# Decoder step: the order of rounding, squares and their sum ahead of the feed-forward

**Profile.** One profiled execution on the slowest core, in us unless ns is written; L12 is line 12 of the kernel. 1 busy time (PEld: TensorE's weight loads), 2 busy tenths in 40 slices (PEclk: granted clock), 3 DMA queues, 4 the chain that ended last, 5 costly groups with the idle time before them and its releaser, 6 DMA issues.

```text
span 895.7 us, 17164 instructions
## 1 busy us (share of the span) xinstructions
PE 836.5 (93%) x6402; PEld 779.7 (87%) x6402; DVE 579.1 (65%) x1266; ACT 455.2 (51%) x940; POOL 359.7 (40%) x330
## 2 busy tenths in 40 slices
PE   5889999899798999999998999999979999999996
PEld 4879887886598999999998998679759899999996
DVE  4558974765598877742535898466669887773342
ACT  4453543636656756543435344553685675654332
POOL 1312310423215655566653330124321566566552
PEclk9999999999899999999999999999999999999999
DMA  8565641386355565545547664129555556554532
GB/s 273 157 151 155 192 121 49 94 250 195 92 150 143 152 178 153 177 144 187 164 121 191 186 194 125 54 79 270 164 143 142 142 159 172 158 172 150 162 112 72
DMA packets 209661, 137.68 MB, mean 154 GB/s; under 512 B 23731, under 2 KB 202459, under 8 KB 209579
## 3 DMA queue, kind: packets, MB, share of 16 engines
q1 hardware_dynamic: 199904, 111.11, 44.1%
q0 software_dynamic: 8544, 22.85, 8.6%
q10 hardware_dynamic: 1131, 2.64, 0.8%
HBM read 131.13 MB, written 5.44 MB: 152 GB/s over the span
## 4 chain that ended last, share of the span: by engine, by line
PE 68%; DVE 10%; issue 9%; DMA 4%; ACT 3%; POOL 3%; DVEq 1%; POOLq 1%; SPq 0%; ACTq 0%
PE banks L1238 19%; PE banks L1239 18%; PE banks L1240 18%; DVE ring_r L1770 3%; DMA ring<-in_w_up 2%; PE banks L1233 2%; PE banks L1470 1%; PE banks L1370 1%; POOL XG L822 1%; DMA rawk<-in_cache_mem_k 1%; DVE phase_r L1688 1%; DVE phase L2041 1%; PE banks L1575 1%; POOL XG L810 1%; DVE XG L2018 1%
## 5 line engine op out<-in xcount | busy, mean ns | idle before, releaser
L1240 PE MATMUL banks<-mix_r,ring_r 128*128 128x288 f32 x960 | 285.5, 297 | 0.0
L1240 PEld LDWEIGHTS banks<-mix_r,ring_r 128*128 128x128 f32 x960 | 183.9, 192 | 0.0
L1238 PE MATMUL banks<-mix_r,ring_r 128*128 128x288 f32 x480 | 150.8, 314 | 13.9 <-DVE ring_r L1770 5.6
L875 POOL TENSOR_TENSOR ring_r<-ring,keysT_r 128x512 fp32r<-128x512 f32 (+2 forms) x36 | 100.1, 2780 | 109.2 <-ACT keysT_r L1118 101.9
L875 POOL TENSOR_TENSOR ring_r<-ring,vals_r 128x512 fp32r<-128x512 f32 (+2 forms) x32 | 88.6, 2769 | 95.9 <-ACT vals_r L1118 95.9
L1240 PE MATMUL banks<-phase_r,ring_r 128*128 128x288 f32 x416 | 122.6, 295 | 0.0
L1238 PEld LDWEIGHTS banks<-mix_r,ring_r 128*128 128x128 f32 x480 | 93.5, 195 | 20.7 <-issue 13.8
L1118 ACT CAST ring_r<-ring 128x1024 fp32r<-128x1024 f32 x60 | 62.4, 1046 | 92.5 <-DMA ring<-in_w_in 65.7
L1239 PE MATMUL banks<-XG_r,ring_r 128*128 128x288 f32 x352 | 105.9, 301 | 0.0
L2041 DVE SCALAR_TENSOR_TENSOR phase<-banks,fpar,phase 128x255 f32<-128x255 f32 (+1 forms) x160 | 76.8, 480 | 38.5 <-ACT phase L1174 31.7
L1239 PE MATMUL banks<-XG_r,vals_r 128*128 128x288 f32 x320 | 94.4, 295 | 0.0
(11 more groups left out here) (310 smaller groups left out, 2050.5 us busy)
## 6 DMA issues: line engine op xcount, KB each, us to landing
ring<-in_w_up SPq DMA_DIRECT2D x88, 512.0 KB, 5.2
ring<-in_w_in SPq DMA_DIRECT2D x36, 512.0 KB, 4.1
ring<-in_w_down SPq DMA_DIRECT2D x16, 1024.0 KB, 5.1
ring<-in_w_down SPq DMA_DIRECT2D x8, 768.0 KB, 4.9
rawk<-in_cache_k POOLq DMA_DIRECT2D x32, 128.0 KB, 2.9
vals<-in_cache_v POOLq DMA_DIRECT2D x32, 128.0 KB, 2.8
ring<-in_w_in SPq DMA_DIRECT2D x16, 256.0 KB, 3.9
rawk<-in_cache_mem_k POOLq DMA_DIRECT2D x16, 256.0 KB, 5.2
```

Source lines behind the costliest of these rows:

```text
L875: g_.tensor_tensor(lo[:, cols], both[:, cols], hi_part[:, cols].bitcast(F32), ALU.subtract).then_inc(w_lo_pool, 1)
L1238: mm(out_, hi_w, hi_x, start=start, stop=False)
L1240: return mm(out_, lo_w, hi_x, start=False, stop=stop)
```

**Timings so far.**

| | us |
|---|---|
| median of 3 runs | 898.45 (897.42 to 899.5) |
| the profiled execution | 898.09 |
| its span in the profile | 895.7 |
| busy in the span: TensorE matmul / VectorE / ScalarE | 836.5 / 579.1 / 455.2 |
| TensorE idle, 232 to 345 us, layer 0's feed-forward | 4.6 |

**Task.**

```python
def rmsnorm(x, g):
    xf = x.astype(jnp.float32)
    y = xf * lax.rsqrt(jnp.mean(xf * xf, axis=-1, keepdims=True) + EPS)
    return (y * g.astype(jnp.float32)).astype(x.dtype)

def conv_ffn(x, g, w_up_l, cw, w_down_l, prev):
    u = rmsnorm(x, g) @ w_up_l
    u, new = causal_dwconv(u, prev, cw)
    a, b = jnp.split(u, 2, axis=-1)
    return (jax.nn.silu(a) * b) @ w_down_l, new
...
    xp = xp + cross_attn(xp, g_xattn[l], w_xq[l], w_xo[l], mk, mv)
    f1, fs1 = conv_ffn(xp, g_ffn[l], w_up[l], ffn_conv_w[l], w_down[l], ...)
```

**Change tried.** VectorE makes the low part of tile m - 1 right behind the residual sum of tile m. The squares leave that loop: ScalarE squares all 8 tiles in a new step "xo_squares" behind the last tile, each into a tile of its own (8 instead of 4, in memory that the later buffers yab use), after the small instruction that loads the table of the reciprocal square root; VectorE adds them there, behind its "rest" of "up" 2. The two low parts 6 and 7 are no longer made behind the norm. TensorE makes the early products of tiles 0 to 3 ahead of the matmul that sums the squares, where it made those of tile 0, and those of tiles 4 to 7 behind it.

```diff
@@ layer_schedule @@
     for m in range(8):
         a("D", "xo", m)
     a("op", "rest", "up", 2, l)
+    a("op", "xo_squares")
     a("D", "ssq", 2)
     a("op", "round", "up", 3, l)
     a("op", "up_split")
@@ buffers @@
-        xo_sq = ph(4, N)
+        at_sq = used[0]
+        xo_sq = ph(KT_D, N)
+        used[0] = at_sq
         yab = [[ph(N), ph(N)] for _ in range(2)]
         sil = [ph(N) for _ in range(2)]
+        used[0] = at_sq + KT_D * N
@@ ScalarE @@
-                    ac(xo_sq[:, m % 4], X[:, m], ACT.Square).then_inc(s["xo_square"], 1)
                     c = par_col(R_FFN, l, m)
                     ac(xu_hi[:, m], X[:, m], ACT.Identity, scale=par[:, c:c + 1]).then_inc(s["xu_hi"], 1)
-                    if m == KT_D - 1:
-                        ac(small[:, 48:49], eps, ACT.Abs_reciprocal_sqrt)
+                elif step == "xo_squares":
+                    ac(small[:, 48:49], eps, ACT.Abs_reciprocal_sqrt)
+                    for k in range(KT_D):
+                        ac(xo_sq[:, k], X[:, k], ACT.Square).then_inc(s["xo_square"], 1)
@@ TensorE @@
                 elif step == "ssq":
                     if args[0] == 2:
-                        first_blocks(l, fill + 1, [0])
+                        first_blocks(l, fill + 1, range(0, KT_D // 2))
                     pe.wait_ge(s["sumsq"], 3 * l + args[0] + 1)
@@
                     if args == (0, 0):
-                        first_blocks(l, fill, range(1, KT_D))
+                        first_blocks(l, fill, range(KT_D // 2, KT_D))
@@ VectorE, residual @@
-                for k in ([m - 1] if m < KT_D - 1 else [m - 1, m]):
-                    if k > 0:
-                        dve.wait_ge(s["xo_square"], KT_D * l + k + 1)
-                        drain()
-                        last = v.tensor_tensor(acc[:], xo_sq[:, 0] if k == 1 else acc[:], xo_sq[:, k % 4], ALU.add)
-                        if k == KT_D - 1:
-                            last.then_inc(s["sumsq"], 1)
-                    if m == KT_D - 1:
-                        early_low(l, 0 if k == m - 1 else 1)
+                if m:
+                    early_low(l, m - 1)
                 if m == KT_D - 1:
-                    for k in range(2, 6):
-                        early_low(l, k)
+                    early_low(l, m)
@@ VectorE, steps @@
+                elif step == "xo_squares":
+                    for k in range(1, KT_D):
+                        dve.wait_ge(s["xo_square"], KT_D * l + k + 1)
+                        drain()
+                        last = v.tensor_tensor(acc[:], xo_sq[:, 0] if k == 1 else acc[:], xo_sq[:, k], ALU.add)
+                    last.then_inc(s["sumsq"], 1)
...
                 elif step == "up_split":
-                    early_low(l, 6)
-                    early_low(l, 7)
                     for n in range(KT_D + 1):
```

**Estimate beforehand.** VectorE's start on the normalised tiles was taken to bound the kernel: 0.45 us later in each of two layers, a little taken back by layout and timing, plus 0.8 us, giving 899.2 us, range 896.9 to 901.0.

**After the run.** The kernel now needs 0.55% more time.

| | before | after |
|---|---|---|
| median of 20 runs, us | 897.68 (894.42 to 905.69) | 902.52 (898.32 to 910.11) |
| ratio after / before | | 1.0055, 95% interval 1.0036 to 1.0074 |
| span of the profiled execution, us | 895.7 | 903.6 |
| layer 0: last residual sum to first gate, us | 24.33 | 26.05 |
| layer 1: the same | 24.71 | 26.32 |

The kernel became slower by 0.55%, 4.8 us of the medians (0.36% to 0.74%, or 3.2 to 6.6 us by the ratio). The table takes its stages between starts of rows of the same kind on VectorE: the last residual sum ahead of the feed-forward (242.11 in the earlier trace rows for the kernel before), the first gate (the product of silu and second half, 266.44 there), the last sum of the down-projection (459.28 there). All four stages of the table ran at a granted clock of 1.00 throughout. The stages are longer by 1.69 and 1.61 us, 3.3 us together.

What follows compares the result with a forecast made beforehand.

Steps and rivals of the forecast that it cites:

- What sets the stage: Feed-forward: VectorE, the busier engine from here on, sets the time by when it begins writing the normalised tiles.
- wait of 1.7 us for the first low part: TensorE's wait at the change: removed, so early products start about 1.7 us sooner per layer, a lead later given back.
- the later wait for VectorE: TensorE's 2.3 us wait further on in the feed-forward: claimed to grow, giving back part of TensorE's lead.
- The time of the sum: VectorE ahead of the norm: low parts 1.0 us, rest of "up" 2 1.7, seven adds 3.7, ending at 249.0 us.
- The wait for the guess: VectorE behind the adds: idle 0.74 us from ones matmul to ScalarE's guess plus 0.50 for the guess, to 250.25.
- the 1.98 us of the two low parts behind the norm: VectorE, kernel before: normalised tiles begin at about 251.6 us, when these two end; after the change, at 252.05.
- The sum: Whole kernel: 0.45 us later in each of two layers, a little taken back by layout and timing: plus 0.8 us.
- The way to the other side: Further on, slack absorbs VectorE's lateness; TensorE keeps 1.1 us or more per layer; time about 896.2 us; no separate chance.

**Why the prediction was wrong.**

It forecast 899.2 us, 896.9 to 901.0, no clear change. Measured were 902.52, and 4.8 us more than before. The main cause is that VectorE gets through the norm and the first normalised tiles later, by 1.7 us in layer 0 and 1.6 us in layer 1, counted from the last residual sum to the first gate, and that this delay stays to the end of each feed-forward: the stages are 1.69 and 1.61 us longer. Per layer, 0.7 us of it is the later begin of the normalised tiles, with 1.5 us of VectorE's time left empty while it waits for ScalarE's guess of the norm. The other 1.0 us is a collision of VectorE with GpSimd, which hit a low part ahead of the normalised tiles before and hits the first normalised tile now.

- **What sets the stage: right in the main.** The prediction said that VectorE's time of beginning the normalised tiles counts, and that TensorE's earlier start would be given back. TensorE did lose its wait of 1.7 us for the first low part, and got 0.7 us for the sum and 1.1 us for the tiles in exchange; within 4 us at the first normalised tiles it fell 12 matmuls, 1.6 us, behind the kernel before, and never made that up. But the reason given, that VectorE is the busier engine from here on, holds for the first 45 us of the stage at most (41.5 us busy for TensorE's 41.0, layer 0, before). In the 172 us behind them TensorE is busy without a gap and VectorE for 105. So TensorE depends on VectorE at the start, and then has no idle time left to catch up in. Nor did the later wait for VectorE grow: it was 2.3 us and is 2.2. Two runs show the coupling: with six of the seven adds left out, the normalised tiles began 2.80 us sooner and the stage was 2.78 us shorter; with four tiles of early products put ahead of the sum's matmul in the kernel before, they began 3.4 us later in layer 1 and the stage was 3.46 us longer.
- **The time of the sum: right.** Low parts, rest and seven adds in this order were to end 6.9 us after the start of the last residual sum; they ended at 6.99.
- **The wait for the guess: near.** It was put at 1.25 us and took 1.51, with nothing on VectorE to fill it (from the matmul that sums over the partitions to the guess it was 0.85 us for 0.74, and 0.1 us passed behind the guess that the prediction had counted with the norm); the norm took 1.65 for 1.8. The tiles began 0.68 us later than before, for a forecast of 0.45. With the adds placed ahead of the rest, which then fills this wait, and ScalarE's squares ahead of its table load, they began 0.98 us sooner than in the kernel after, and the stage of layer 1, which ran at a granted clock of 1.00, was 1.01 us shorter.
- **The step that failed: the 1.98 us of the two low parts behind the norm, taken as their own work.** The prediction let the kernel before begin its normalised tiles where these end and took the whole 1.98 us away from the path. Their own work was about 0.95 us (five others in a row took 2.23, the first 0.51 and each further one about 0.44). The other 1.03 us were a stall while GpSimd ran its share of the low part of "up" 3, and such a stall is not removed with the instruction that it hits. In the kernel after, GpSimd's instruction ran from 251.20 us and hit a write of the normalised tile, 1.30 us for 0.26 (1.41 for 0.48 in layer 1). From the first normalised tile to the first gate it took 15.90 us for 14.86, which is the missing 1.04. With GpSimd held until these tiles were done, the write took 0.27 us, and the first gate came 1.02 and 0.92 us sooner. The Trainium skill, page "SBUF — State Buffer", section "Who interferes with whom", says that a VectorE instruction with two inputs from SBUF contends with a GpSimd instruction that reads SBUF; the low part and the write of the normalised tile both have two such inputs. The traces agree: the instruction that began second took longer, VectorE's by 1.0 us in both kernels, GpSimd's by 1.2 us when it was held back.
- **The sum: 0.8 us forecast, 3.3 us in the traces' stages, 4.8 us timed (3.2 to 6.6).** Of the 2.5 us between the first two, 2.0 are the stall in two layers and 0.5 the longer wait less the shorter norm. What is left of 4.8 lies inside the interval, which holds 3.3; an unchanged second timing gave 0.45% (0.18% to 0.72%), 4.0 us. The mean granted clock was 0.978 and 0.979 in the two timings of the kernel after, for 0.980 and 0.982 in 48 runs of the kernel before: as an estimate, 0.002 of 900 us is 3.6 us more at the lower level and 1.8 us lost. That TensorE's clock falls more often in the changed kernel would explain the rest; it is possible and was not shown.
- **The way to the other side** (VectorE has slack further on and TensorE keeps its lead) did not happen: the lateness at the first gate, 1.72 us in layer 0, was still 1.69 at the end of the stage.

The halves of the change belong together: the late sum with TensorE's old order measured 0.95% slower than before, TensorE's new order with the early sum 0.83%, both together 0.55%. The intervals touch or overlap, and the first has a lower mean clock in it (0.970 for 0.980); the clean comparison is layer 1's stage, which ran at a granted clock of 1.00: with TensorE's new order alone it is 3.46 us longer than before, with both halves 1.61.

**What to carry to other kernels.**

When an engine has to wait for another's short answer (here the guess of the norm), keep independent work behind the request and not ahead of it: the rest of 1.75 us ahead of the sum delayed the request and left 1.5 us of wait empty. Before you count an instruction as removed, compare its duration with that of its like: what is above that may be a collision with another engine, which here moved to the next instruction instead of going away. The share of busy time over a whole stage does not say who sets it: VectorE, busy for 146 of 217 us, delayed a TensorE that was busy for 213. Two engines' orders around one hand-over have to be moved together, since the right number of early products depends on when the sum comes.

**What the runs showed of the hardware.**

- VectorE and GpSimd held each other up, each with two inputs from SBUF, and the one that began second took longer. A write of 32 columns took 1.30 us for 0.26 with GpSimd's 512-column subtraction (1.43 us) beside it; the other way about, GpSimd's took 2.59 us beside VectorE's 1536-column one, which kept its 1.75.
- TensorE's granted clock fell from 2.4 to 1.2 GHz for a few us at differing places of the same program. Inside the feed-forwards each fall came while TensorE had waits or within 1.5 us behind one. The wait of 1.8 us for VectorE, some 42 to 47 us behind the last residual sum, stands in 13 of the 16 stages that were traced; a fall followed it in 5 of them, among them both of the kernel after timed again, where the clock was 0.57 in the next 4 us and the stage 1.5 us longer. By the end of 5.5 us of idleness the clock had fallen in both of two stages: the matmul with ones behind it took 1.33 us for 0.75, and in layer 0 the clock was 0.71 in the 5 us from its start.
- The spread of the times goes with the clock: in the 20 runs of the kernel after, the mean clock was 0.982 to 0.985 in the five fastest and 0.969 to 0.971 in the three slowest.
